# Key rows rotated per core, so that a core's own chunks end each quarter: own rows loaded once, near-distance products 64 wide

**Trace summary.** One profiled execution on the slowest core, in us unless ns is written; L12 is line 12 of the kernel. 1 busy time (PEld: TensorE's weight loads), 2 busy tenths in 40 slices (PEclk: granted clock), 3 DMA queues, 4 the chain that ended last, 5 costly groups with the idle time before them and its releaser, 6 DMA issues.

```text
span 312.4 us, 4655 instructions; the slowest of 8 cores (300.5 to 312.4 us)
## 1 busy us (share of the span) xinstructions
PE 268.2 (86%) x1658; PEld 217.7 (70%) x1664; DVE 262.1 (84%) x409; ACT 184.0 (59%) x354; POOL 169.4 (54%) x141
## 2 busy tenths in 40 slices
PE   7999999959999778867688878698689999999980
PEld 7999998939679678866678745355347766666660
DVE  6378959862899989999989899959989888889886
ACT  3366676964999978999978412265200048795300
POOL 2020024098425775997498339996928508687111
PEclk9999999986999998957999999799979999999996
DMA  7989926922268997595950499220075000000002
GB/s 173 270 247 291 339 79 173 288 80 67 78 201 235 329 289 234 125 275 160 332 186 2 108 277 339 84 50 18 3 168 234 0 0 2 0 0 1 2 36 99
DMA packets 12006, 45.90 MB, mean 147 GB/s; under 512 B 1616, under 2 KB 1632, under 8 KB 10752
## 3 DMA queue, kind: packets, MB, share of 16 engines
q1 hardware_dynamic: 7728, 30.17, 32.2%
q0 software_dynamic: 4256, 15.45, 16.8%
HBM read 43.51 MB, written 1.05 MB: 143 GB/s over the span
## 4 chain that ended last, share of the span: by engine, by line
PE 40%; POOL 20%; DMA 14%; DVE 13%; issue 7%; ACT 4%; POOLq 0%; DVEq 0%; ACTq 0%
PE psum L1009 8%; DMA w_hi<-w_tiles 7%; PE psum L1058 6%; DVE mask L1465 5%; POOL wo_lo_begin L703 4%; DMA late_w_hi<-w_tiles 4%; POOL prob_lo L733 4%; DMA wo_hi<-w_out 3%; PE psum L1015 3%; POOL x_lo L703 3%; PE psum L1244 3%; PE psum L1315 3%; PE psum L1245 2%; PE psum L1267 2%; PE psum L1243 2%
## 5 line engine op out<-in xcount | busy, mean ns | idle before, releaser
L1465 DVE TENSOR_SCALAR_CACHE_REDUCE mask<-score,bound 128x2048 bf16<-128x2048 f32 x32 | 75.0, 2345 | 1.0
L703 POOL TENSOR_TENSOR w_lo<-w_lo_whole,w_hi 128x1024 fp32r<-128x1024 f32 x12 | 28.7, 2388 | 19.0 <-DMA w_hi<-w_tiles 19.0
L1009 PE MATMUL psum<-xw_hi,w_hi 128*128 128x256 f32 (+1 forms) x112 | 35.0, 312 | 4.3 <-POOL w_lo L703 1.7
L1009 PE MATMUL psum<-xw_lo,w_hi 128*128 128x256 f32 (+1 forms) x112 | 34.4, 307 | 0.0
L1009 PE MATMUL psum<-xw_hi,w_lo 128*128 128x256 f32 (+1 forms) x112 | 34.2, 305 | 0.0
L965 ACT ACTIVATE prob_hi<-psum 128x512 fp32r<-128x512 f32 x28 | 16.8, 599 | 27.1 <-PE psum L1245 19.6
L1009 PEld LDWEIGHTS psum<-xw_hi,w_hi 128*128 128x128 f32 x112 | 22.3, 199 | 6.5 <-issue 4.0
L1244 PE MATMUL psum<-qa_mix,ka_mix 128*128 128x512 f32 x40 | 24.0, 599 | 0.1
L703 POOL TENSOR_TENSOR x_lo<-x_lo_whole,x_hi 128x2048 fp32r<-128x2048 f32 x2 | 9.1, 4574 | 25.8 <-ACT x_hi L804 25.8
L1058 PE MATMUL psum<-x_hi,kk_hi 128*128 128x256 f32 x64 | 19.8, 309 | 3.8 <-POOL x_lo L703 3.8
L1009 PEld LDWEIGHTS psum<-xw_lo,w_hi 128*128 128x128 f32 x112 | 22.4, 200 | 0.6
(11 more groups left out here) (245 smaller groups left out, 872.7 us busy)
## 6 DMA issues: line engine op xcount, KB each, us to landing
w_lo_whole<-w_tiles SPq DMA_DIRECT2D x14, 512.0 KB, 9.1
x_lo_whole<-x_parts SPq DMA_DIRECT2D x6, 1024.0 KB, 8.8
w_hi<-w_tiles POOLq DMA_DIRECT2D x12, 512.0 KB, 7.5
wo_hi<-w_out POOLq DMA_DIRECT2D x8, 512.0 KB, 8.5
late_w_lo_whole<-w_tiles SPq DMA_DIRECT2D x6, 512.0 KB, 5.9
late_w_hi<-w_tiles POOLq DMA_DIRECT2D x6, 512.0 KB, 8.4
wo_lo_begin_whole<-w_out SPq DMA_DIRECT2D x6, 512.0 KB, 12.4
x_lo_whole<-x_parts SPq DMA_DIRECT2D x4, 512.0 KB, 10.6
```

What stands on the lines that cost most here:

```text
L703: return g.tensor_tensor(lo, whole, hi.bitcast(F32), ALU.subtract)
L1009: last = pe.matmul(o, a, b, start=(n == 0), stop=(n == len(triples) - 1))
L1465: v.tensor_scalar(mask[:, columns(1)], score[:, columns(1)], bound[:, :], None, ALU.is_ge, ALU.add, accum_out=tests[:, 0, 1:2]).then_inc(c ...
```

**Old kernel.**

| what | before |
|---|---|
| median of 3 runs, us | 316.36 (313.24 to 318.88) |
| the profiled execution: its time, us | 314.25 |
| the profiled execution: span of the slowest core, us | 312.4 (cores: 300.5 to 312.4) |
| busy share of the span: PE, DVE, ACT, POOL | 86%, 84%, 59%, 54% |
| moved by DMA in the span, MB | 45.90 |
| chain that ended last: PE, POOL, DMA, DVE, issue, ACT | 40%, 20%, 14%, 13%, 7%, 4% |

**Computes.**

```python
CHUNK, TOPK_MAX, A_HEADS, HEAD_DIM, IDX_HEADS = 64, 256, 8, 64, 4
proj = x @ w_in                                  # x (2048, 1024), w_in (1024, 2756)
# qa, ka, va, ga, qi, ki, wi, qb, kb, vb, gb = columns of proj
dots = einsum('qhd,sd->qhs', qi, ki)             # 4 index heads, all 2048 keys
score = einsum('qh,qhs->qs', wi * idx_scale, relu(dots))
score = where(key_chunk <= query_chunk, score, -inf)
idx = top_k(score, 256)
logits = einsum('qhd,qkd->qhk', qa, ka[idx]) * 64 ** -0.5
logits -= slope[h] * abs(t_query - idx)          # ALiBi over the true distance
p = softmax(where(idx // CHUNK <= query_chunk, logits, -inf))
ya = einsum('qhk,qkd->qhd', p, va[idx])
yb = sink_window_attention(qb, kb, vb, sinks)    # query chunk c reads key chunks c-1 and c
y = concat(ya * silu(ga), yb * silu(gb)) @ w_out
out = layer_norm(2 ** 0.25 * x + y)
```

**Modification.** The chunks of a core become `core`, `core+8`, `core+16` and `core+24`. Each core gets the rows rotated by `64*(7-core)`, so that its own chunk is the last 64 rows of each quarter and the chunk ahead of it the 64 rows before; rows that the rotation brought to the front are marked as not visible by their number. The own rows and their windows are loaded first, as two pieces of 256 rows, and serve the keys and values of these columns too; the other 4 x 384 rows come in four pieces of 384, each in two halves by the contraction dimension, into two slots (before: three slots of 256 rows). The key units handed from TensorE to ScalarE and VectorE are now one of 4 x 128 columns and four of 384, where there were four of 512. The near-distance product of a scan covers the last 64 columns of a bank instead of 512; that of the logits is done for the last unit of 128 keys of a chunk instead of for the last four. The tables `upper`, `power` and `heads` shrink. All five order strings are written anew (not shown).

```diff
-X_ITEMS = [("x", c) for c in range(4)] + [("w", 1)] + [("x", c) for c in range(4, NXC)] + [("w", 0)]
-N_X = len(X_ITEMS)
-X_ON_POOL = (5, 7)
-X_SLOTS = 3
-HALVED = (0, 1)
...
+N_X = 2 + SLOTS
+X_ON_POOL = ((3, 1), (4, 1))
+X_SLOTS = 2
+X_STEPS = [(c, half) for c in range(N_X) for half in range(2)]
 N_STEPS = len(X_STEPS)
-
+N_UNITS = 1 + SLOTS
...
+def key_view(unit, bank):
+
+    return bank.rearrange("p (w s t) -> p s w t", w=2, t=CH) if unit == 0 else bank[:, 0:REST]
+
+
+def key_columns(unit, t):
+
+    if unit == 0:
+        return t.rearrange("p (s n) -> p s n", n=512)[:, :, REST:512].rearrange("p s (w t) -> p s w t", w=2)
+    return t[:, 512 * (unit - 1):512 * (unit - 1) + REST]
...
-        heads = sb(ctx, "heads", [P, 2, H * CH], BF16)
+        heads = sb(ctx, "heads", [P, H * CH], BF16)
...
-            x_hi = sb(first, "x_hi", [P, X_SLOTS, KT, XC], F32R)
-            x_lo, x_lo_whole = split_place(first, "x_lo", [P, X_SLOTS, KT, XC])
+            x_hi = sb(first, "x_hi", [P, X_SLOTS, KT, REST], F32R)
+            x_lo, x_lo_whole = split_place(first, "x_lo", [P, X_SLOTS, KT, REST])
...
-            upper = sb(second, "upper", [P, SLOTS, 512], F32R)
-            power = sb(second, "power", [P, 2, H, P], F32R)
+            upper = sb(second, "upper", [P, P], F32R)
+            power = sb(second, "power", [P, H, 3 * CH], F32R)
...
             def load_x(n):
-                m, half = X_STEPS[n]
-                kind, c = X_ITEMS[m]
-                if kind == "x" and c >= X_SLOTS:
+                c, half = X_STEPS[n]
+                if c - 2 >= X_SLOTS:
                     sp.wait_ge(vals_mm, c - X_SLOTS + 1)
-                sp.dma_start(of_half(x_places(m)[2], half), of_half((x_parts if kind == "x" else x_windows)[c], half)).then_inc(x_arrival(n)[0], 16)
+                sp.dma_start(of_half(x_places(c)[2], half), of_half(x_windows[1 - c] if c < 2 else x_parts[c - 2], half)).then_inc(x_arrival(n)[0], 16)
...
             def make_heads():
                 pool.wait_ge(const_in[0], 16 * 3)
-                for side in range(2):
-                    g.tensor_scalar(heads[:, side, :].rearrange("p (h q) -> p h q", q=CH),
-                                    halves[:, 0:HD].unsqueeze(1).broadcast_to([P, H, CH]), halves[:, HD + side:HD + side + 1], None,
-                                    ALU.mult).then_inc(heads_ok, 1)
+                g.tensor_copy(heads[:, :].rearrange("p (h q) -> p h q", q=CH),
+                              halves[:, 0:HD].unsqueeze(1).broadcast_to([P, H, CH])).then_inc(heads_ok, 1)
...
-            def hi_ki(g):
-                act.wait_ge(keys_mm, 2 * g + 2)
-                ks = slice(512 * g, 512 * g + 512)
-                copy(ki_hi[0:HD, ks], psum[0:HD, g % 2, :])
-                copy(ki_hi[HD:P, ks], psum[0:HD, g % 2, :]).then_inc(ki_hi_ok, 1)
...
+            def hi_ki(unit):
+                act.wait_ge(keys_mm, pieces_until(unit))
+                src = key_view(unit, psum[0:HD, unit % 2, :])
+                copy(key_columns(unit, ki_hi[0:HD, :]), src)
+                copy(key_columns(unit, ki_hi[HD:P, :]), src).then_inc(ki_hi_ok, 1)
...
+            def unit_of_piece(c):
+                return max(c - 1, 0)
+
+            def columns_of_piece(c):
+
+                return (slice(XC, 2 * XC), slice(0, XC))[c] if c < 2 else slice(0, REST)
+
             def keys(c):
                 pe.wait_ge(*x_split(c, 0))
                 if c == 0:
                     pe.wait_ge(w_lo_ok[0], KK + 1)
-                g = c // 2
-                if g >= 2:
-                    pe.wait_ge(ka_lo_ok, g - 1)
-                n, s = c % 2, c % X_SLOTS
+                if c >= 3:
+                    pe.wait_ge(ki_lo_ok, c - 2)
+                    pe.wait_ge(ka_lo_ok, c - 2)
+                o = psum[:, unit_of_piece(c) % 2, columns_of_piece(c)]
+                hi, lo, _ = x_places(c)
                 for k in range(KT):
-                    if k == KT // 2 and c in HALVED:
+                    if k == KT // 2:
                         pe.wait_ge(*x_split(c, 1))
-                    for m, (w, x) in enumerate(((kk_hi, x_hi), (kk_hi, x_lo), (kk_lo, x_hi))):
-                        last = pe.matmul(psum[:, g % 2, XC * n:XC * n + XC], w[:, k, :], x[:, s, k, :],
+                    for m, (w, x) in enumerate(((kk_hi, hi), (kk_hi, lo), (kk_lo, hi))):
+                        last = pe.matmul(o, w[:, k, :], x[:, k, :],
                                          start=(k == m == 0), stop=(k == KT - 1 and m == 2))
                 last.then_inc(keys_mm, 1)
...
+                if c >= 3:
+                    pe.wait_ge(va_left, c - 2)
+                o = psum[:, 2 + unit_of_piece(c) % 2, columns_of_piece(c)]
+                pe.matmul(o, va_mix[:, 0, :], hi[:, 0, :], start=True, stop=False)
                 for k in range(KT):
-                    pe.matmul(o[0:HD], va_mix[:, k, 0:HD], x_lo[:, s, k, :], start=False, stop=False)
+                    pe.matmul(o[0:HD], va_mix[:, k, 0:HD], lo[:, k, :], start=False, stop=False)
                 for k in range(1, KT):
-                    last = pe.matmul(o, va_mix[:, k, :], x_hi[:, s, k, :], start=False, stop=(k == KT - 1))
+                    last = pe.matmul(o, va_mix[:, k, :], hi[:, k, :], start=False, stop=(k == KT - 1))
...
                     near = s // 2 == p
-                    last = products(o, [(qa_ext[:, p, h, :], ka_ext[:, ks])] +
-                                    ([(power[:, s % 2, h, :], upper[:, s, :])] if near else []))
+                    last = pe.matmul(o, qa_ext[:, p, h, :], ka_ext[:, ks], start=True, stop=not near)
+                    if near:
+                        last = pe.matmul(o[:, 512 - CH:512], power[:, h, CH * (1 - s % 2):CH * (1 - s % 2) + P], upper[:, CH:P], start=False, stop=True)
...
-                both = mask[:, KO[s // 2] + P * kt:KO[s // 2] + P * kt + P]
+                both = mask[rows, KO[s // 2] + P * kt:KO[s // 2] + P * kt + P]
                 o = psum[:, logits_bank(s, u), :]
-                near = kt - (REACH[s] // P - 4)
-                pe.matmul(o, both, heads[:, s % 2, :], start=True, stop=False)
+                near = kt == REACH[s] // P - 1
+                pe.matmul(o, both, heads[rows, :], start=True, stop=False)
                 pe.matmul(o, ka_mix[:, ks], qa_mix[:, s // 2, :, rows], start=False, stop=False)
-                last = pe.matmul(o, ka_ext[:, ks], qa_ext[:, s // 2, :, rows], start=False, stop=near < 0)
-                if near >= 0:
-                    last = pe.matmul(o, upper[:, s, P * near:P * near + P], power[:, 0, :, 0:CH], start=False, stop=True)
+                last = pe.matmul(o, ka_ext[:, ks], qa_ext[:, s // 2, :, rows], start=False, stop=not near)
+                if near:
+                    last = pe.matmul(o, upper[:, :], power[:, :, CH:2 * CH], start=False, stop=True)
...
-            def low_ki(g):
-                dve.wait_ge(ki_hi_ok, g + 1)
-                ks = slice(512 * g, 512 * g + 512)
-                for half in range(2):
-                    last = v.tensor_tensor(ki_lo[HD * half:HD * half + HD, ks], psum[0:HD, g % 2, :],
-                                           ki_hi[0:HD, ks].bitcast(F32), ALU.subtract)
-                last.then_inc(ki_lo_ok, 1)
...
+            def low_ki(unit):
+                dve.wait_ge(ki_hi_ok, unit + 1)
+                src, hi = key_view(unit, psum[0:HD, unit % 2, :]), key_columns(unit, ki_hi[0:HD, :].bitcast(F32))
+                v.tensor_tensor(key_columns(unit, ki_lo[0:HD, :]), src, hi, ALU.subtract)
+                v.tensor_tensor(key_columns(unit, ki_lo[HD:P, :]), src, hi, ALU.subtract).then_inc(ki_lo_ok, 1)
...
 def chunks_of(core):
-    return [core, 15 - core, 16 + core, 31 - core]
+    return [core + CORES * s for s in range(SLOTS)]
+
+
+def shift_of(core):
+
+    return CH * (CORES - 1 - core)
...
+        quarters = np.roll(x, shift_of(core), axis=0).reshape(SLOTS, 512, D)
+        windows = np.concatenate([quarters[:, REST + CH * i:REST + CH * i + CH].reshape(OWN, D) for i in range(2)])
```

More of the change, by code:

```diff
@@ L83, in w_loads, with pieces_until, value_tile, value_tiles @@
     return sum(w_slot(j) == w_slot(i) for j in range(first, i + 1))
-X_ITEMS = [("x", c) for c in range(4)] + [("w", 1)] + [("x", c) for c in range(4, NXC)] + [("w", 0)]
-N_X = len(X_ITEMS)
-X_ON_POOL = (5, 7)
-X_SLOTS = 3
-HALVED = (0, 1)
-X_STEPS = [(m, half) for m, (kind, c) in enumerate(X_ITEMS) for half in ((0, 1) if kind == "x" and c in HALVED else (None,))]
-N_STEPS = len(X_STEPS)
[L96 to L102, removed]
+N_X = 2 + SLOTS
+X_ON_POOL = ((3, 1), (4, 1))
+X_SLOTS = 2
+X_STEPS = [(c, half) for c in range(N_X) for half in range(2)]
+N_STEPS = len(X_STEPS)
+N_UNITS = 1 + SLOTS
+def pieces_until(unit):
+    return unit + 2
+def key_view(unit, bank):
[4 more added lines that the diff above has]
+    return t[:, 512 * (unit - 1):512 * (unit - 1) + REST]
+def value_tile(kt):
+    if kt % 4 == 3:
+        return kt // 4
```

(97 more changed lines are left out.)

133 lines of the change are left out of this document (59 added, 74 removed).

**Forecast.** The prediction took the chain of waits to the last key piece, ahead of VectorE's search, as the bound. Savings of 6.5, 1.4 and 1.55 us sum to 9.5, less 0.5 for later waits, giving 307.4 us, range 300 to 314.

**Outcome.** The kernel now needs 2.4% more time.

The changed kernel is slower: 322.9 us (median of 4 runs, 322.4 to 323.4) against 315.84 us, a ratio of 1.024 with a 95% interval of 1.0195 to 1.0289: slower beyond doubt, but the low end lies just under 2%. In the profiled executions the span of the slowest core went from 312.4 to 321.3 us.

The account below looks back on a forecast made before the run.

Parts of the forecast that it names:

- The sum: Whole kernel: 6.5 us ahead of the search, 1.4 us of logits products and 1.55 us on GpSimd, together 9.5 us saved.
- TensorE can give back its idle time and the low clock, about 6.5 us: Ahead of the search: TensorE's idle time, 4.2 us, and the last key piece's low clock, 2.4 us, come off the path.
- the chain of before: Before the search: waits reach the last key piece through its GpSimd split, 4.50 us, then its 24 products, 5.50 us.
- Six near-distance products at 0.234 us, 1.4 us: Logits in the last two slots, where TensorE is full: six products fewer at 0.234 us each save 1.4 us.
- One head pattern on GpSimd, 1.55 us on the chain: GpSimd: one of two head patterns goes, taking 1.55 us off the chain.
- The way in which it could end slower, 323 us: Last two row pieces: two 384-row buffers make TensorE wait some 6 us each, delaying the search; slower by over 2%: 0.08.

**Why the prediction was wrong.**

The main cause of the slowdown is one line that the prediction never priced: the mask product of the logits contracts over the 64 rows of its slot instead of over all 128. With that product and its head patterns alone put back the changed kernel took 311.3 us instead of 322.9, 1.2% faster than the kernel before; with them alone narrowed in the kernel before, that kernel took 325.0 us against 315.0, 3.5% slower. A slot is one of the four chunks of a core, and a unit is 128 keys for the 64 queries of a slot. In the stretch of slots 2 and 3, 28 units in which TensorE is full, the edit costs 7.5 and 7.0 us.

- **The sum held only what the change takes away.** The forecast counted near-distance products, row bytes and a GpSimd pattern. It saw the halved head patterns as work saved on GpSimd (1.55 us), but did not ask what the other half of that edit, a matmul of 64 rows in every unit, does in the engine that paces the last stage. This is the step that failed. Forty such products, one a unit, stand between products over 128 rows. In slots 2 and 3 the start of each moved from 0.238 to 0.329 us behind the one ahead of it, and the start of the second product after it from 0.461 to 0.653 us behind its own: 0.283 us a unit. The trace shows the gap, and the two kernels above show that the row count makes it. The Trainium skill, TensorEngine Tiling (Array Packing), section Key Properties, says that changing the tiling mode of the array drains TensorE; its section Available Configurations lists tiles of 64 rows as modes of their own. By that rule each such product would pay on the way in and on the way out; the trace agrees, with 0.09 and 0.19 us. That list has 128 rows by 64 columns as a mode too, and by the same rule such a product would pay as well; the trace does not agree there, with 0.17 us from start to start and no gap (last section). Whether the time is the drain itself or weights that cannot be loaded ahead is not told apart here.

- **"TensorE can give back its idle time and the low clock, about 6.5 us": missed.** What was foreseen for TensorE happened: the last key product ended at 65.1 us instead of 72.5, and the granted clock from 60 to 80 us was 1.00 instead of 0.83. But the search on VectorE began at 82.5 us instead of 80.9 (medians over the cores). The forecast took the chain of before as the only one and did not add up VectorE's own work ahead of the search. With one row split moved from VectorE to GpSimd the search began at 80.7 us, and VectorE needed 30.8 us instead of 33.4 from its first score sum to there; with three quarters of the bytes of the last pieces left out it began at 81.2 us. Each is one run, and shifts of 1.3 and 1.9 us are small beside the 5 us by which the cores of one execution differ. They rule out that the rows' arrival alone holds the search, and speak for VectorE's load in its fixed order; how much is due to each is not shown.

- **"Six near-distance products at 0.234 us, 1.4 us": about right.** With the mask product over 128 rows and these products put back as well, the stretch of slots 2 and 3 grew from 36.86 to 38.05 us, by 1.2 us. In the time of the whole kernel that difference does not show (310.4 against 311.3 us, with intervals that overlap).

- **"One head pattern on GpSimd, 1.55 us on the chain": open.** GpSimd spends 0.62 us on the one pattern where the two took 3.12. The kernel before with one pattern and the mask product over 64 rows started slot 0 at 189.1 us instead of 191.2, but single cores lie 7 to 9 us apart there. The changed kernel started it at 187.5 us with one pattern, and at 188.5 and 187.2 us in two kernels with both. No kernel had the mask product over 128 rows with one pattern less.

- **The way in which it could end slower, 323 us, had the right number by luck.** It named waits for row pieces in two buffers of 384 rows. There is such a wait, 13.2 us of transfer on the chain of the slowest core, and four of the eight cores have it. But with a quarter of those bytes the kernel still took 320.4 us in one run, while putting the mask product back over 128 rows took 11.6 us away.

What is left of the change, with the mask product over 128 rows, is a gain of 3.7 us (1.2%, interval 0.6 to 1.7%) against 9 forecast, and most of it is not a shorter path. The mean over the eight cores fell by only 1.4 us, from 306.85 us (six runs) to 305.43 us (three runs), while the slowest core, which sets the time, came closer to it: 3.2 us above the mean instead of 6.4. In the profiled executions the medians over the cores were 306.8 and 306.1 us. By stretches, the search starts 1.4 us later, the way from there to slot 0 is 3.8 us shorter (105.4 us instead of 109.2), the way from slot 0 to slot 2 is 1.5 us longer (59.5 us, at a granted clock of 0.89 instead of 0.99), slots 2 and 3 are 1.0 us shorter and the end 1.8 us longer. So the work that went did give something back, ahead of slot 0, and the stages behind it took it again. What moved the clock and the spread of the cores was not tested.

The lower clock may have a part in the 322.9 us too: from slot 0 to slot 2 the changed kernel took 63.6 us at a granted clock of 0.83, against 58.0 us at 0.99 before. With the mask product over 128 rows again it was 59.5 us, so the two losses are not told apart in that stretch; in slots 2 and 3 the clock was 1.00 in both kernels, and the 7.5 us there are the product's.

**What to carry to other kernels.**

Price every edit in the engine that paces its stage, also the one that looks like pure saving: a matmul that contracts over fewer rows streams as many columns as before, 512 here, and it cost 0.28 us each time it stood between full-height ones. When transfers or products ahead of a stage get shorter, add up the in-order work of the engine that starts the stage before you count on the gain; an idle gap is worth only what no other work will fill. And when a stretch is as busy as before at the same full clock but holds fewer instructions, compare start-to-start distances, not durations.

**What the hardware showed that was not expected.**

- A narrow product showed a gap on one side only, that of the rows. In `vals` a product with 64 output columns (`128*64`) follows one with 128 (`128*128`) without a gap, 0.17 us after it for 384 streamed columns, as its neighbours do. The product behind the eight starts at 33.16 us, 8 x 0.17 us after the first of them. Timeline of PE, changed kernel:

```profile
31.43 0.33 PE L1068 MATMUL psum<-x_hi,kk_lo 128*128 128x384 f32 x1
31.60 0.33 PE L1080 MATMUL psum<-x_hi,va_mix 128*128 128x384 f32 x1
31.77 1.55 PE L1082 MATMUL psum<-x_lo,va_mix 128*64 128x384 f32 x8
33.16 1.38 PE L1084 MATMUL psum<-x_hi,va_mix 128*128 128x384 f32 x7
```

- Splits on VectorE and GpSimd hold each other up. A split of 128x1536 took 1.76 us on VectorE as a rule, but 5.05 us when GpSimd was in the middle of one of its own, and so on every core of the changed kernel. Timelines of VectorE and then of GpSimd, changed kernel:

```profile
32.55 5.05 DVE L1389 TENSOR_TENSOR x_lo<-x_lo_whole,x_hi 128x1536 fp32r<-128x1536 f32 x1
```

```profile
31.97 4.01 POOL L708 TENSOR_TENSOR x_lo<-x_lo_whole,x_hi 128x1536 fp32r<-128x1536 f32 x1 [11.88 <-ACT x_hi L804]
...
59.31 3.79 POOL L708 TENSOR_TENSOR w_lo<-w_lo_whole,w_hi 128x1024 fp32r<-128x1024 f32 x1 [2.60 <-DMA w_hi<-w_tiles]
```

GpSimd ends at 31.97 + 4.01 = 35.98 us, and VectorE ends 1.62 us after that, at 37.60: about its usual time once GpSimd is done. The GpSimd split at 59.31, 3.79 us where 2.38 is usual, falls together with the two VectorE splits of 5.6 us ahead of the search. The Trainium skill, SBUF — State Buffer, section SBUF: two separate sides, describes a port pair that VectorE, with two SBUF inputs, and GpSimd take in turn for a whole instruction. By that rule the later one would wait for the earlier one's end, and the trace agrees with the 1.62 us above.
